# Attention steps of a fused block: projection evacuations of VectorE moved behind key selection and scaling

### Which function is being tuned?

```python
h = rmsnorm(x, attn_norm[l]); z = h @ w_in[l]
yA = forgetting_attention(qA, kA, vA, fA, forget_bias[l])        # 8 heads, causal softmax
yB = dsa_attention(rope(qB), rope(kB), vB, rope(qI), rope(kI), wI)
     # score = sum_h relu(qI.kI)*wI ; keep the top 128 keys ; softmax over them
r  = retention(rope(qC), rope(kC) * HEAD_DIM ** -0.5, vC)
yD = sliding_window_gqa(rope(qD), rope(kD), vD, attn_sinks[l])   # softmax with a sink
branch = einsum('bsnc,ncd->bsnd', [yA, yB, yC, yD], w_branch[l])
merged = sum(sigmoid(gates) * branch)
x = x + merged @ w_out[l]                                        # then a feed-forward part
```

### What was edited?

In each step of `attention` the loop that evacuates the projections that ended in this step stands at the end of the step's work on VectorE, behind the top-k parts and the scaling of the probabilities, and no longer ahead of both. The additions that complete rope for the projections of the step before keep their place. Retention turns, and the other engines' programs, are as they were.

```diff
@@ attention(name, l, c), VectorE, in the loop over s
                         for p in ENDS[t][s - 1]:
                             if roped(p):
                                 rope_add((l,) + p)
-                    for p in ENDS[t][s]:
-                        evacuate((l,) + p)
                     if name == "A":
                         for _ in range(TOPK_SPREAD[c][s]):
                             topk_part(l, part)
...
                             last = nc.vector.tensor_scalar(prob(s, hh, n), prob(s, hh, n), inv_sum[:, at:at + 1], None,
                                                            ALU.mult, ALU.add, accum_out=unused_sum[:, hh:hh + 1])
                         last.then_inc(prob_ready, 1)
+                    for p in ENDS[t][s]:
+                        evacuate((l,) + p)
```

### What does the profiler show before the change?

One profiled execution on the slowest core, in us unless ns is written; L12 is line 12 of the kernel. 1 busy time (PEld: TensorE's weight loads), 2 busy tenths in 40 slices (PEclk: granted clock), 3 DMA queues, 4 the chain that ended last, 5 costly groups with the idle time before them and its releaser, 6 DMA issues.

```text
span 3083.4 us, 41557 instructions
## 1 busy us (share of the span) xinstructions
PE 2962.6 (96%) x16720; PEld 2338.7 (76%) x16720; DVE 1435.7 (47%) x2742; ACT 744.2 (24%) x1593; POOL 1618.2 (52%) x1126
## 2 busy tenths in 40 slices
PE   7999999999999999999999999999999987899998
PEld 5767777777777877777777777777878587678886
DVE  4654342354555026533433435552242387787721
ACT  3333331111111023333322111111122223311110
POOL 5434555656555664344555565556634254566664
PEclk9999999999999999999999999999999999899999
DMA  6434444545666544344444456665444000345554
GB/s 217 149 124 137 157 150 158 177 150 177 225 232 225 191 164 168 134 137 150 147 167 156 150 169 231 244 232 185 154 157 137 14 3 23 109 164 191 191 194 141
DMA packets 133711, 492.01 MB, mean 160 GB/s; under 512 B 14848, under 2 KB 14848, under 8 KB 132880
## 3 DMA queue, kind: packets, MB, share of 16 engines
q1 hardware_dynamic: 70736, 260.86, 25.9%
q0 software_dynamic: 61200, 222.85, 20.0%
q10 hardware_dynamic: 1584, 5.64, 0.5%
HBM read 487.17 MB, written 2.13 MB: 159 GB/s over the span
## 4 chain that ended last, share of the span: by engine, by line
PE 83%; DVE 6%; POOL 5%; issue 4%; DMA 1%; ACT 1%; POOLq 0%; DVEq 0%; SPq 0%; ACTq 0%
PE dense L780 22%; PE dense L782 21%; PE dense L781 21%; POOL raw_lo L2703 3%; PE scores L1033 2%; PE O L1067 2%; PE turned L1055 2%; PE scores L780 1%; PE scores L781 1%; PE scores L782 1%; PE O L1101 1%; DMA weights_hi<-stream 1%; PE dense L1224 1%; PE O L843 1%; PE scores L1087 1%
## 5 line engine op out<-in xcount | busy, mean ns | idle before, releaser
L2703 POOL TENSOR_TENSOR raw_lo<-raw,weights_hi 128x1024 fp32r<-128x1024 f32 x425 | 1021.1, 2403 | 70.4 <-DMA raw<-stream 36.9
L780 PE MATMUL dense<-h_hi,weights_hi 128*128 128x512 f32 x2208 | 889.2, 403 | 11.0 <-DVE h_lo L1904 9.3
L782 PE MATMUL dense<-h_hi,raw_lo 128*128 128x512 f32 x2208 | 866.4, 392 | 0.0
L781 PE MATMUL dense<-h_lo,weights_hi 128*128 128x512 f32 x2208 | 865.7, 392 | 0.0
L2693 POOL DMA_DIRECT2D weights_hi<-stream x425 | 244.7, 576 | 1157.5 <-PE dense L782 1041.5
L780 PEld LDWEIGHTS dense<-h_hi,weights_hi 128*128 128x128 f32 x2208 | 418.2, 189 | 138.4 <-issue 50.4
L782 PEld LDWEIGHTS dense<-h_hi,raw_lo 128*128 128x128 f32 x2208 | 417.6, 189 | 90.7
L781 PEld LDWEIGHTS dense<-h_lo,weights_hi 128*128 128x128 f32 x2208 | 419.1, 190 | 80.8
L780 PE MATMUL dense<-hidden_hi,weights_hi 128*128 128x512 f32 x528 | 206.8, 392 | 2.0 <-POOL raw_lo L2703 2.0
L781 PE MATMUL dense<-hidden_lo,weights_hi 128*128 128x512 f32 x528 | 206.1, 390 | 0.0
L782 PE MATMUL dense<-hidden_hi,raw_lo 128*128 128x512 f32 x528 | 206.0, 390 | 0.0
(11 more groups left out here) (424 smaller groups left out, 4442.6 us busy)
## 6 DMA issues: line engine op xcount, KB each, us to landing
raw<-stream SPq DMA_DIRECT2D x473, 512.0 KB, 3.5
weights_hi<-stream POOLq DMA_DIRECT2D x425, 512.0 KB, 4.6
decays<-stream ACTq DMA_DIRECT2D x8, 512.0 KB, 4.2
gates<-f_scratch SPq DMA_DIRECT2D x2, 1536.0 KB, 8.9
x<-x_in SPq DMA_DIRECT2D x2, 1024.0 KB, 7.6
dft<-dft SPq DMA_DIRECT2D x4, 512.0 KB, 5.2
out<-x SPq DMA_DIRECT2D x4, 512.0 KB, 2.6
gates<-f_scratch SPq DMA_DIRECT2D x2, 512.0 KB, 4.2
```

The costliest lines, as they stand in the source:

```text
L780: nc.tensor.matmul(to, wh, xh, start=first, stop=False)
L781: nc.tensor.matmul(to, wh, xl, start=False, stop=False)
L782: return nc.tensor.matmul(to, wl, xh, start=False, stop=final)
L2703: nc.gpsimd.tensor_tensor(lo, src, hi, ALU.subtract).then_inc(weights_lo, 1)
```

### What were the times without the change?

| what | before |
|---|---|
| median of 3 runs | 3087.28 us (3082.64 to 3088.22) |
| profiled execution, its own time | 3085.24 us |
| its span | 3083.4 us |
| granted TensorE clock, mean | 0.982 |
| PE busy (matmul) | 2962.6 us, 96% |
| DVE busy | 1435.7 us, 47% |
| ACT busy | 744.2 us, 24% |
| POOL busy | 1618.2 us, 52% |
| chain that ended last | PE 83%, DVE 6%, POOL 5%, issue 4%, DMA 1%, ACT 1% |

### What was predicted before the run?

TensorE was taken to bound the kernel, 2962.6 us busy in 3083.4. Waits ended gave 6.5 us gained, waits made 2 us lost: 4.5 us of gain, 3082.8 us, range 3076 to 3091.

### Did it help?

Change in run time: -0.38%.

| what | before | after |
|---|---|---|
| median of 6 runs each | 3087.67 us (3082.64 to 3088.22) | 3074.11 us (3072.9 to 3075.4) |
| ratio | | 0.9962, 95% interval 0.9952 to 0.9972 |
| profiled execution, its own time | 3085.24 us | 3074.36 us |
| its span | 3083.4 us | 3072.5 us |

The account below looks back on a forecast made before the run.

Parts of the forecast that it names:

- The place: Fourth A turn, unread: step 1's swap holds up six selection operations and the scaling that step 2's transposes need.
- recorded waits for probabilities: TensorE's transposes waited 6.8 us in three places for scaled probabilities, placed in the fourth A turn; about 5 us gained.
- The late branch products: Fourth B turn, two layers: bank free near 338.6 against a gate start at 338.02, a wait of 0.6 us each.
- slivers in other turns: Small losses elsewhere that, with the fourth B turn's waits, were taken as 2 us lost.
- the margin was reckoned as nil: Third B turn: evacuation ends near 295.7, gate starts at 295.74; 12 us lost if twelve such turns ran late, slower 0.10.
- The wait for the exponentials: Scores on TensorE waited 2.9 us once for exponentials; half of it was counted as gained.

### Why was the prediction wrong?

**The main cause: the fourth A turn of each layer, by VectorE's idle time.** In step 1 of that turn VectorE stood idle for 4.33 us ahead of the evacuation of q (the query projection of branch B), until ScalarE had made the swapped copy, with six selection operations and the scaling queued behind it. The change puts these into the idle time: what is left of it is 0.37 us and another 0.28 us (0.29 in layer 1). The turn became 3.61 us shorter in layer 0 and 3.83 us in layer 1, 7.4 us together. With the new order in A turns only the kernel became 0.2% faster (ratio 0.998, 0.9971 to 0.9989); with it in B and D turns only, not at all (1.0, 0.9992 to 1.0009).

**The place was forecast, its size was not.** The prediction put the gain into this turn, unread, and held that a change is worth only the waits of TensorE that it ends or makes: 6.8 us of recorded waits for probabilities in three places, of which it counted 5. That is the step that failed: 7.4 us were measured in its place, while the recorded waits, with the new one for the late branch product, shrank by only 2.3 us. TensorE's waits are not what the turn loses. In layer 0 they fell from 3.96 us (3.14, 0.30 and 0.52) to 2.02 us (1.00 and 1.02), 1.94 of the 3.61 us; the rest did not show as a wait, as the matmuls behind the wait of 3.14 us ran at the lower clock (four score matmuls in 1.88 us, after the change in 1.13) and so met VectorE's late results later. VectorE's chain set all three steps. Filling its idle time is what counts: with the selection alone moved ahead of the evacuation, the idle time fell by 2.97 us and the turn of layer 0 by 2.97 us. With the scaling alone moved ahead, TensorE's wait of 3.14 us for the probabilities vanished, one of 2.68 us for row maxima took its place, and the turn gained 0.1 us; in that order the scaling waited for ScalarE's exponentials instead (1.16 and 0.76 us), so part of the idle time only moved.

**The slow clock behind the wait was not the cost.** The granted clock fell to the lower of its two levels, 1.2 GHz, for 3.4 us (layer 0) and 6.8 us (layer 1) at TensorE's wait, and no longer does after the change, which looks like 5 us of gain. With 12 matmuls more on TensorE in place of the wait the clock stayed at 2.4 GHz (1.00 against 0.94 over 186.5 to 215 us), and the turn still took 17.76 us against 17.77 (steps 2 to 4): TensorE waited 0.87 and 0.99 us for VectorE instead. The measured price of the lower clock was thus 0.0 us in layer 0, and in layer 1 0.2 us against the first profile (16.81 against 17.03 us) and 0.0 to 0.2 us against three others of the kernel before (16.82 to 16.97 us). The Trainium skill (TensorE: Matmul & The Clock Gate, section Terms) prices time at half rate at half of that time. An estimate by it would be 1.7 and 3.4 us. The runs here do not agree with it in this turn, since VectorE's chain was the longer one.

**The late branch products cost about what was said where they were seen, and less elsewhere.** The forecast was a wait of 0.6 us in the fourth B turn of each layer and slivers in other turns, 2 us in all. The B turns became 0.50 and 0.52 us longer, 1.0 us together, with a recorded wait of 0.23 us in layer 0; in the third B turn, where the margin was reckoned as nil, no matmul waited.

**The wait for the exponentials was misread.** Half of its 2.9 us was to be gained. It is 2.94 us before and after, in the fourth D turn of layer 1. The step behind it did become shorter, from 12.33 to 10.67 us, in three of the four profiles with the new order in B and D turns; in the fourth the clock fell to its lower level there and it took 12.29 us. In one profile with the old order there and no time at the lower clock, TensorE waited another 1.57 us for exponentials instead, and the step took 12.31 us. As far as these profiles show, the new order saves 1.6 us there where the clock stays up and nothing where it falls.

**The rest of the 13.6 us is not settled.** The turns that the change touches give 6.4 us (7.4 - 1.0), or 8.1 us where the D turn gains, against 4.5 us forecast. So 1.9 or 3.6 us of what the forecast missed lie in its terms. The other 5.5 to 7.1 us had no term in it: it subtracted from 3087.28 us, the median of three executions between 3082.6 and 3088.2 us. The medians differ by 13.6 us, by 10.9 us when the two kernels were timed again (0.9968, 0.9956 to 0.9979; 8.1 us are a ratio of 0.9974). Single executions of the kernel before spread over 10 us (3079 to 3089), those of the changed one over 3.5 us (3072 to 3076). The shortest of each, 3079.3 and 3072.3 us, differ by 7.0 us, near what the turns give.

Longer executions go with a lower granted clock: in the later timings of the kernel before, those above 3085 us have a mean of 0.980 to 0.983, those below 3082 us 0.982 to 0.985. Profiles differ by 3 us in the mixer layer's recurrent part, whose order nobody touched, with more or less time at the lower clock. The profile of the kernel with the new order in A turns only was a long one of its kind (3081.1 us, where the shortest took 3073.2). It spent 554.2 us between the starts of matmuls 8600 and 11280 of TensorE's list, behind the attention turns, where the other ten profiles spent 548.0 to 549.7, with 30.7 us at the lower clock against 17.1 to 20.5. Three more profiles of the kernel before came out at 3080 to 3082 us, so none shows where an execution of 3088 us spends its time. Whether the new order also keeps the kernel out of such executions stays open: with it in A turns only some still took 3079 to 3081 us, while the twelve timed executions of the changed kernel all stayed below 3076 us. The forecast's low end, 3076 us, would have held the gain of the changed turns (3087.7 - 8.1 = 3079.6 us), but not this rest.

**What was right:** that the change acts by idle time of VectorE ahead of a rope product, that this is in the fourth A turn, and that a late branch product in the fourth B turn gives some of it back.

### What carries over to other kernels?

Where an in-order engine waits at the head of its queue for something late, with ready work queued behind, size the gain of a new order by that engine's idle time in the steps where it is the longest chain, not by the recorded waits of the engine that it feeds: 3.7 us of idle time filled gave 3.6 us, while 3.14 us of recorded wait, taken away by moving the scaling alone, gave 0.1. Idle time in other steps did not count here: over the whole kernel VectorE's idle time ahead of these rope products fell by 54.7 us, and 6 to 8 us of it showed. Two lines of the view of the rope product's source line, VectorE's idle time ahead of it in us and how often, by what ended it, before and after:

```profile
ACT swapped L1494: 182.8, 39
```

```profile
ACT swapped L1494: 128.1, 38
```

### What was not expected of the hardware?

The same wait is followed by a slow stretch of the clock in one execution and not in another. In the fourth D turn of layer 1 TensorE waited 2.94 us in all of these profiles; in seven of the eleven the clock fell to its lower level behind it, for 3.4 us, and in four it did not. The windows view of 1540 to 1560 us has a granted clock of 0.91 before, 1.00 after and 0.91 in the second profile of the changed kernel, in this order:

```profile
1540.00:1560.00 20.00, 17.06 (x77) 13.07 (x76) 12.96 (x30) 7.65 (x21) 10.57 (x8) 0.91 0.40 124
```

```profile
1540.00:1560.00 20.00, 17.06 (x90) 13.47 (x89) 11.10 (x33) 8.65 (x27) 9.25 (x6) 1.00 0.44 153
```

```profile
1540.00:1560.00 20.00, 17.05 (x79) 13.19 (x78) 11.57 (x32) 8.11 (x25) 9.29 (x8) 0.91 0.40 124
```

A single profile of a kernel can thus not say which stretches at the lower clock belong to it.
